# The wide expert tile of a mixture-of-experts step: three column tiles of 32 become one of 64 and one of 32

**Profiler page.** The page is one execution under the profiler, slowest core; times in us unless marked ns, Lnnn a source line. Parts: engine busy times, 40 slices in busy tenths (PEclk is TensorE's granted clock), DMA queues, the critical chain, the costliest instruction groups (busy, mean ns, idle before and its releaser), DMA issues.

```text
span 873.7 us, 12591 instructions
## 1 busy us (share of the span) xinstructions
PE 791.9 (91%) x4966; PEld 529.7 (61%) x4966; DVE 342.4 (39%) x533; ACT 245.5 (28%) x363; POOL 73.0 (8%) x43
## 2 busy tenths in 40 slices
PE   1999998999999998899999999999999999797562
PEld 1999986999998986654545545454545445333221
DVE  6465849547465675742221212222221312101105
ACT  2345435776553422311111111111111111101000
POOL 1010003001344081000000000000000000000000
PEclk9999998999998999699999999999999999899877
DMA  9975353253434248969999999999999999999991
GB/s 318 284 251 160 134 193 107 93 186 100 142 97 145 97 145 311 415 210 415 412 412 414 413 414 412 414 413 413 415 411 414 411 414 412 367 414 390 411 396 75
DMA packets 75726, 263.27 MB, mean 301 GB/s; under 512 B 11168, under 2 KB 12064, under 8 KB 66720
## 3 DMA queue, kind: packets, MB, share of 16 engines
q1 hardware_dynamic: 69760, 256.53, 76.5%
q10 hardware_dynamic: 5920, 6.08, 2.5%
HBM read 260.48 MB, written 2.10 MB: 301 GB/s over the span
## 4 chain that ended last, share of the span: by engine, by line
PE 77%; DMA 7%; DVE 7%; SPq 3%; ACT 2%; issue 2%; POOL 2%; ACTq 0%; DVEq 0%; POOLq 0%
PE ps L908 21%; PE ps L532 14%; PE ps L981 10%; PE ps L887 6%; PE ps L917 5%; PE ps L522 4%; DMA gu<-in_w_e_up 4%; PE ps L779 3%; DMA dn<-in_w_e_down 2%; PE ps L798 2%; SPq L409 2%; PE ps L811 2%; PE ps L689 2%; DMA rawL<-in_w_in 1%; DVE wlo L1375 1%
## 5 line engine op out<-in xcount | busy, mean ns | idle before, releaser
L908 PE MATMUL ps<-gu,xg 128*64 128x512 f32 (+1 forms) x1088 | 209.0, 638 | 26.2 <-DMA gu<-in_w_e_up 26.2
L908 PEld LDWEIGHTS ps<-gu,xg 128*64 128x64 f32 (+1 forms) x1088 | 64.9, 134 | 164.5 <-issue 157.0
L532 PE MATMUL ps<-aT,whi 128*128 128x256 f32 x800 | 152.6, 289 | 3.9 <-DVE aT L1400 3.8
L532 PEld LDWEIGHTS ps<-aT,whi 128*128 128x128 f32 x800 | 129.2, 196 | 5.5 <-DVE aT L1400 4.3
L1375 DVE TENSOR_TENSOR wlo<-rawL,whi 128x2048 fp32r<-128x2048 f32 x43 | 99.7, 2321 | 55.1 <-ACT whi L1056 55.0
L532 PE MATMUL ps<-aT,wlo 128*128 128x256 f32 x400 | 114.7, 287 | 0.0
L981 PE MATMUL ps<-dn,hidT 128*64 128x512 f32 (+1 forms) x544 | 102.2, 597 | 2.6 <-DMA dn<-in_w_e_down 2.6
L1825 DVE SCALAR_TENSOR_TENSOR hid<-ps,small,sil 128x256 f32<-128x256 f32 x28 | 13.6, 484 | 215.3 <-ACT sil L1286 215.3
L1056 ACT CAST whi<-rawL 128x2048 fp32r<-128x2048 f32 x43 | 81.8, 1908 | 40.4 <-DMA rawL<-in_w_in 17.7
L532 PEld LDWEIGHTS ps<-aT,wlo 128*128 128x128 f32 x400 | 78.5, 196 | 0.0
L1286 ACT ACTIVATE sil<-ps 128x256 f32<-128x256 f32 x28 | 10.8, 386 | 223.1 <-PE ps L908 223.1
(11 more groups left out here) (250 smaller groups left out, 825.2 us busy)
## 6 DMA issues: line engine op xcount, KB each, us to landing
gu<-in_w_e_gate SPq DMA_DIRECT2D x128, 512.0 KB, 10.1
gu<-in_w_e_up SPq DMA_DIRECT2D x128, 512.0 KB, 11.8
dn<-in_w_e_down SPq DMA_DIRECT2D x64, 1024.0 KB, 11.4
rawL<-in_w_in SPq DMA_DIRECT2D x36, 512.0 KB, 5.6
rawL<-in_w_gate SPq DMA_DIRECT2D x32, 512.0 KB, 4.3
rawL<-in_w_out SPq DMA_DIRECT2D x8, 512.0 KB, 4.4
rawL<-in_w_br_diff SPq DMA_DIRECT2D x4, 512.0 KB, 4.0
xin<-in_x SPq DMA_DIRECT2D x2, 512.0 KB, 6.7
```

Of the source, the lines that this page charges most:

```text
L532: last = mm(ps[:, bank, off:off + TOKENS], wv[w][:, k, c0:c0 + P], aT[:, a, 4 * half + k, :], start=first, stop=half == 1 and k == 3 and ( ...
L908: last = mm(ps[c:c + w, G_BANK, :].rearrange("p (j c) -> p j c", j=2), xg[r // 2][:, 4 * h + k, (r % 2) * P + c:(r % 2) * P + c + w], gu[x ...
```

**Old kernel.**

- median of three runs: 875.65 us
- time of the profiled execution: 875.65 us
- its span: 873.7 us
- TensorE busy (PE): 791.9 us, 91%
- TensorE weight loads (PEld, overlap PE): 529.7 us, 61%
- VectorE, ScalarE, GpSimd busy: 342.4, 245.5, 73.0 us
- DMA, mean over the span: 301 GB/s
- gate/up matmuls of the expert steps (L908): 209.0 us in 1088 records
- down matmuls of the expert steps (L981): 102.2 us in 544 records

**Task.**

```python
N_EXPERTS = 64; TOP_K = 8; N_GROUPS = 8; TOPK_GROUPS = 4; EXPERT_HIDDEN = 256

def block(inp):
    xb, cb = inp
    hid = jax.nn.silu(jnp.einsum('nd,edh->neh', xb, w_e_gate)) * jnp.einsum('nd,edh->neh', xb, w_e_up)
    hid = hid * cb[..., None].astype(hid.dtype)
    return jnp.einsum('neh,ehd->nd', hid, w_e_down)
```

**Change tried.** The 96 slots of the wide expert were three tiles of 32 columns; they are now one tile of 64 and one of 32. The list is read by `gate_up`, by the down projection and, on the host, for the table that says which column belongs to which expert; that table comes out the same. Pair and quad steps stay as they are.

```diff
 TILES = (((0, 64, 0), (64, 64, 1)),
-         ((0, 32, 0), (32, 32, 0), (64, 32, 0), (96, 32, 1)),
+         ((0, 64, 0), (64, 32, 0), (96, 32, 1)),
          ((0, 32, 0), (32, 32, 1), (64, 32, 2), (96, 32, 3)))
```

**Predicted.** TensorE and the weight stream were taken as level around the change, the later quad steps as DMA-bound. 12 to 13 us per wide step, 25 us for two, less 7.5 us slack, left about 17 us: 892 us, range 875 to 901.

**Outcome.** Slower: a run takes 2.3% more time than it did.

The changed kernel takes 896.94 us (four runs, 896.77 to 897.78) against 876.6 us for the kernel before, run beside it: a ratio of 1.0229, with a 95% interval of 1.0215 to 1.0244. That is 20.3 us slower.

A forecast was written before the change was run, and what follows sets the result against it.

The forecast's parts named there:

- strongest way to the other side: Wide steps: unlike widths overlap as equal ones do, time stays at 875.7 us; chance of within 0.3% 0.28.
- A record's cost: Gate/up: full-width, 64- and 32-column records take 0.45, 0.22, 0.11 us; two of 64 or four of 32 overlap completely.
- indirect sign: Trace before: records start 0.07 us early from 64 to 32 columns, 0.17 from 64 to 64; some 0.1 us a switch.
- 1.95 us a slice: Wide steps: 64-column tile alone, switch, two 32-column tiles together, switch back; about 1.95 us where it was 0.88.
- The slack of 7.5 us: First quad step: 4.87 us PE idle for weights, and gate/up of 9.66 instead of 7.07 us, absorb 7.5 us.
- The delayed loads: Delayed steps hold back buffer refills; DMA-bound quad steps behind carry the rest, about 17 us, to the end.
- The load that the prediction named, at 754.27 us: Buffer refills, resumed at 754.27 us before the change, which the delayed steps would hold back.

**Why the prediction was right, and what it left out.**

It forecast 892 us in a range of 875 to 901 us, slower at 70%. The time was 896.94 us, and the mechanism that it named, that tiles of two widths don't overlap, is the one that the runs show. Its strongest way to the other side, that they overlap as equal ones do, would have left gate/up at 7.0 us. **The main cause: a 64-column tile and a 32-column tile don't run side by side on TensorE. Splitting the 96 slots of the wide expert as 64 + 32 makes the two widths take turns, so gate/up of a wide step takes 15.83 us where four overlapping tiles of 32 took 7.0 us, and down 7.94 us where they took 3.6 us: 26.5 us more of TensorE for the two steps. Slack takes up 7.7 us of them, and 1.7 us are added at the end of the kernel; 20.3 us were measured.**

1. *A record's cost is the overlap, not the width.* The prediction read 0.45, 0.22 and 0.11 us a record for full, half and quarter width as the same 0.44 us shared by one, two or four tiles. With only the 64-column tile left in the wide steps, its 16 records still took 6.96 us, 0.44 us each. Right.

2. *A change of width empties the array.* For this the prediction had only an indirect sign: at a change of width the next records start 0.07 us instead of 0.17 us ahead of the modelled end. In the changed kernel a slice takes 15.83 / 8 = 1.98 us: the 64-column tile alone, then the two others together, and two switches. The first records of the two widths start in turn, the 64-column ones at 712.9 and 713.4 us, the 32-column ones from 713.9 us on. With all slices of one width run before those of the other, gate/up fell to 14.22 us and down to 7.40 us, and the kernel to 892.26 us; that gives 0.134 us a switch. A cost in proportion to width with 0.55 us for each switch, which explains 1.98 us just as well, would have given 9.2 us of gate/up and about 878 us there, so it is out. The sum closes: 2 x 0.87 (6.96 us / 8, the lone tile's slice) + 2 x 0.134 = 2.01 us against 1.98 us. The Trainium skill, "TensorEngine Tiling (Array Packing)", section "Key Properties", says that "Changing tiling mode (not just tile) drains the TensorE"; by that rule going from 64 to 32 columns waits until the array is empty. The traces agree: 1.98 us a slice, with no overlap of the two widths, and 0.134 us besides for each switch.

3. *The size on TensorE.* Forecast 1.95 us a slice, 15.5 us of gate/up, 7.8 us of down and 25 us for both steps; measured 1.98, 15.83, 7.94 and 26.5 us. The term that was mis-sized is the switch, 0.134 us in place of 0.1 us. Since a record took 0.435 us and not 0.44, a slice came out only 0.03 us longer than forecast, which is 24 x 0.03 = 0.7 us for the 24 slices of gate/up and down in both steps. Most of the rest of the 1.5 us is rounding: 8 slices of 1.95 us are 15.6 us and not 15.5, and (15.5 - 7.0) + (7.8 - 3.6) = 12.7 us per step make 25.4 us and not 25.

4. *The slack of 7.5 us.* The prediction took it as 4.87 us of waiting and 2.6 us of slow gate/up in the first quad step. Up to the start of the second quad step this held: 781.87 us before, 801.09 us after, less the 0.4 us by which the run was late already, is 18.8 us of delay, and 26.5 - 18.8 = 7.7 us absorbed. It gave no reason why the slow gate/up should become fast again, so that this part of the sum came out right was in part luck. The cause is the clock: after the idle 4.87 us the granted clock was 0.50 of full speed until 752 us, 1.2 in place of 2.4 GHz, then 0.72 until 754 us and 1.00 behind. The 9.66 us weighted by it, 4.16 x 0.50 + 2.00 x 0.72 + 3.50 x 1.00, are 7.0 us at full clock. In the changed kernel TensorE doesn't stand idle there, the clock stays at 1.00, and the same work takes about 7.1 us in place of 9.66 us.

5. *What was missed.* The last down projection took 5.34 us in the changed kernel and 3.64 us before, at a granted clock of 0.68 against 1.00. It comes behind waits for weights in both, and it lies on the chain that ends last: 1.7 us. The gate/up of the last two quad steps was slower too, 24.7 against 23.1 us, but the waits for weights between its parts and ahead of the two downs fell from 23.9 to 22.3 us and took that up. The forecast sum is 25 - 7.5 = 17.5 us, put as about 17; with the measured terms it is 26.5 - 7.7 + 1.7 = 20.5 us, against 20.3 us measured.

6. *The delayed loads.* The forecast said that the late steps hold back the loads into their buffers and that the quad steps behind, bound by DMA, carry this to the end. That was right. The first loads behind each half of the second wide step's gate/up went out at 731.51 and 734.94 us before and at 749.51 and 757.45 us after; DMA fell to 193, 254 and 183 GB/s in the stretches of the wide steps, 20.1 us of stream lost against before; and the later quad steps wait for weights in both kernels. The load that the prediction named, at 754.27 us, is another: it waits for the first half of the first quad step's gate/up, behind the 4.87 us of waiting. That only what is over the slack reaches the end was also shown by halves: with the mixed tiles in the down projection alone TensorE had 8.7 us more to do and the kernel took 3.4 us longer (879.15 us), with them in gate/up alone 17.7 and 10.9 us (886.59 us).

**What to carry to other kernels.**

Choose the column tiles of one group of matmuls by equal width, even if a wider tile would save instructions: here three tiles of 32 beside a fourth were free, and 64 + 32 + 32 cost more than twice the time (15.83 against 7.0 us of gate/up). Count matmul time by the tiles that run side by side, not by records or columns; a 64-column tile without a partner cost as much as a full-width one, 0.44 against 0.45 us a record. Where unlike widths can't be avoided, group the work by width. Here that took 4.3 us of switches off TensorE and brought the kernel from 896.94 to 892.26 us; the lost overlap, most of the cost, stays.

**What the runs showed that was not expected.**

- The slow first gate/up of the quad steps is a matter of the clock and not of weights that come late: 9.66 us at a granted clock that starts at 0.50 after 4.87 us of idling, 7.1 us at 1.00 when TensorE comes busy into it. Added work ahead of a wait was therefore cheaper than its length: 2.6 us came back from the clock alone.
- The clock also takes. The last down projection, 3.64 us before, took 5.34 us at 0.68 in the changed kernel and 5.34 us with the mixed tiles in down alone, but 3.64 us with them in gate/up alone and with the slices grouped by width. The waits for weights just ahead of it were 1.88 and 2.06 us where it was slow, and 1.03, 1.47 and 1.73 us where it was fast, in one profiled execution of each kernel. A kernel whose end alternates between waiting and bursts can move by 1.7 us for this reason alone.
- A switch of tile width costs 0.134 us, the same from 12 switches in gate/up as from 4 in down.
